# Hybrid decoder layer: Silu in one pass, attention products two steps later, another order of the first loads

## The edit

- Swish and conv gate: ScalarE's Tanh and Identity passes, and VectorE's products that made x * sigmoid(x) of them, become one Silu pass of ScalarE each; the tables of halved constants go with them. VectorE's swish loop only scales. SyncE stores swish chunk c before it waits for chunk c-1's store and reads that back.
- Attention: VectorE's reciprocal of a pair of heads goes from step 9 to 11, its scale from 12 to 14 and its two products from 14 and 15 to 15 and 16 (counted from the pair's first step). The accumulators have three pairs of buffers for two. The denominators lie on 64 partitions of 16 for 128 of 8.
- The beginning: the load of the third row tile (n = 2) waits until the first weights are in, that of the eleventh (n = 10) until the third weights are in. The second weights wait for the seventh row tile; the third and fourth then follow at once, where each waited for a row tile before.

```diff
@@ -323,6 +317,11 @@
             blk, tt = ORDER[n // 8], n % 8
             if n >= 3:
                 e.wait_ge(*s0_xn.at(n - 3))
+
+            if n == 2:
+                e.wait_ge(*kv_w_in[0].at())
+            if n == 10:
+                e.wait_ge(*kv_w_in[2].at())
             for h in range(2):
                 rows = sl(blk * TB + 2 * tt + h, 64, 16)
                 e.dma_start(out=nb["xt"][n % 3][64 * h:64 * h + 64, :], in_=xe[rows, :]
@@ -691,9 +690,7 @@
 
         def gate(c):
             e.wait_ge(*P.full(("gate", blk, c)))
-            if c:
-                e.wait_ge(*P.done(("gate", blk, c - 1)))
-            e.activation(out=gth[:], in_=pair(("gate", blk, c))[:], func=AF.Tanh, scale=0.5).then_inc(*gth_made.tick(blk, c))
+            e.activation(out=mixT[:, c, :], in_=pair(("gate", blk, c))[:], func=AF.Silu).then_inc(*P.freed(("gate", blk, c)))
 
         for c in range(8):
             if c:
@@ -708,6 +705,8 @@
                          scale=0.5).then_inc(*P.freed(("glu", blk, c)))
             if c:
                 squares(c - 1)
+        if blk == 2:
+            e.wait_ge(*h_stored.at())
         gate(0)
         gate(1)
         squares(7)
@@ -719,18 +718,13 @@
         for c in range(8):
             i = c % 2
             if c >= 2:
-                e.wait_ge(*swish_made.at(blk, c - 2))
+                e.wait_ge(*sw_stored[i].at(blk, c - 2))
             e.wait_ge(*y_scaled.at(blk, c))
             for g in range(4):
                 n = 4 * c + g
-                m = e.activation(out=lnb["th2"][i][:, g, :], in_=y[:, n, :], func=AF.Tanh, scale=vec05[:, 0, n:n + 1],
-                                 bias=vec05[:, 1, n:n + 1])
-            m.then_inc(*th2_made.tick(blk, c))
-            for g in range(4):
-                n = 4 * c + g
-                m = e.activation(out=lnb["vp"][i][:, g, :], in_=y[:, n, :], func=AF.Identity, scale=vec025[:, 0, n:n + 1],
-                                 bias=vec025[:, 1, n:n + 1])
-            m.then_inc(*vp_made.tick(blk, c))
+                m = e.activation(out=lnb["swb"][i][:, g, :], in_=y[:, n, :], func=AF.Silu, scale=vecq[:, 1, n:n + 1],
+                                 bias=vecq[:, 2, n:n + 1])
+            m.then_inc(*swish_made.tick(blk, c))
             if c < 5:
                 gate(3 + c)
 
@@ -756,11 +750,6 @@
             e.wait_ge(*taps_made.at())
         tap_weights(0)
         tap_weights(1)
-        def gated(c):
-            e.wait_ge(*gth_made.at(blk, c))
-            e.scalar_tensor_tensor(out=mixT[:, c, :], in0=gth[:], scalar=1.0, in1=pair(("gate", blk, c))[:],
-                                   op0=ALU.add, op1=ALU.mult).then_inc(*P.freed(("gate", blk, c)))
-
         for c in range(8):
             ub = cvb["ubf"][c % 2]
             if blk == 2 and c % 4 == 0:
@@ -794,12 +783,7 @@
                 taken(c - 1)
             if 1 <= c < 7:
                 tap_weights(c + 1)
-        if blk == 2:
-            e.wait_ge(*h_stored.at())
-        gated(0)
-        gated(1)
         taken(7)
-        gated(2)
         mean, rstd, tmp = lnb["mean"], lnb["rstd"], lnb["tmp"]
         e.wait_ge(*P.full(("S", blk)))
         e.wait_ge(*P.full(("Q", blk)))
@@ -822,19 +806,8 @@
                 e.wait_ge(*rstd_made.at(blk))
             e.tensor_tensor(out=yc, in0=yc, in1=each(rstd), op=ALU.mult).then_inc(*y_scaled.tick(blk, c))
 
-        scaled(0)
         for c in range(8):
-            i = c % 2
-            if c < 7:
-                scaled(c + 1)
-            e.wait_ge(*vp_made.at(blk, c))
-            e.wait_ge(*th2_made.at(blk, c))
-            if c >= 2:
-                e.wait_ge(*sw_stored.at(blk, c - 2))
-            e.scalar_tensor_tensor(out=lnb["swb"][i][:], in0=lnb["th2"][i][:], scalar=1.0, in1=lnb["vp"][i][:], op0=ALU.add,
-                                   op1=ALU.mult).then_inc(*swish_made.tick(blk, c))
-            if c < 5:
-                gated(3 + c)
+            scaled(c)
 
     def pw_dve(e, blk):
         for c in range(8):
@@ -844,7 +817,7 @@
             e.wait_ge(*P.full(key))
             for q in range(4):
                 out = mixT[:, co, :].rearrange("p (s q j) -> p q s j", q=4, j=64)[:, q]
-                m = e.scalar_tensor_tensor(out=out, in0=by_steps(pair(key)[:, 256 * q:256 * q + 256]), scalar=pwb05[:, co:co + 1],
+                m = e.scalar_tensor_tensor(out=out, in0=by_steps(pair(key)[:, 256 * q:256 * q + 256]), scalar=pwb[:, co:co + 1],
                                            in1=out, op0=ALU.add, op1=ALU.mult)
             m.then_inc(*P.freed(key))
 
@@ -863,18 +836,23 @@
             for q in range(4):
                 e.dma_start(out=us[32 * q:32 * q + 32], in_=u_s[c % 2, :, :, q, :].rearrange("g c j -> c g j")
                             ).then_inc(*(u_in[c % 2].tick(blk, c) if q == 3 else u_in[c % 2].tick(blk, c, q)))
-        for c in range(8):
-            e.wait_ge(*swish_made.at(blk, c))
-            if c >= 2:
-                e.wait_ge(*sw_in.at(blk, c - 2))
-            elif blk == 3:
-                e.wait_ge(*sw_in.at(2, c + 6))
-            e.dma_start(out=sw_s[c % 2].rearrange("q c g j -> (q c) g j"), in_=lnb["swb"][c % 2][:]).then_inc(*sw_stored.tick(blk, c))
-            e.wait_ge(*sw_stored.now())
-            for g in range(4):
-                e.dma_start(out=lnb["swT"][32 * g:32 * g + 32, c, :].rearrange("p (q j) -> p q j", q=4),
-                            in_=sw_s[c % 2, :, :, g, :].rearrange("q c j -> c q j")
-                            ).then_inc(*(sw_in.tick(blk, c) if g == 3 else sw_in.tick(blk, c, g)))
+
+        for c in range(9):
+            if c < 8:
+                e.wait_ge(*swish_made.at(blk, c))
+                if c >= 2:
+                    e.wait_ge(*sw_in.at(blk, c - 2))
+                elif blk == 3:
+                    e.wait_ge(*sw_in.at(2, c + 6))
+                e.dma_start(out=sw_s[c % 2].rearrange("q c g j -> (q c) g j"), in_=lnb["swb"][c % 2][:]
+                            ).then_inc(*sw_stored[c % 2].tick(blk, c))
+            if c:
+                b = c - 1
+                e.wait_ge(*sw_stored[b % 2].at(blk, b))
+                for g in range(4):
+                    e.dma_start(out=lnb["swT"][32 * g:32 * g + 32, b, :].rearrange("p (q j) -> p q j", q=4),
+                                in_=sw_s[b % 2, :, :, g, :].rearrange("q c j -> c q j")
+                                ).then_inc(*(sw_in.tick(blk, b) if g == 3 else sw_in.tick(blk, b, g)))
 
 
     def q_pe(e, blk):
@@ -1026,7 +1004,7 @@
                 values(k - LAG)
 
     def acc_of(hp, h):
-        return atb["acc"][hp % 2 * 2 + h]
+        return atb["acc"][hp % 3 * 2 + h]
 
     def half_of(ap, c):
 
@@ -1048,8 +1026,8 @@
             if k >= LAG and (k - LAG) % 3 == 2:
                 hp, c, _ = step_of(k - LAG)
                 key = ("o", blk, hp, 0, c)
-                if hp >= 2:
-                    e.wait_ge(*mixb_made.at(blk, hp - 2, 0))
+                if hp >= 3:
+                    e.wait_ge(*mixb_made.at(blk, hp - 3, 0))
                 e.wait_ge(*P.full(key))
                 e.copy(out=half_of(acc_of(hp, 0)[:], c), in_=bank(4).rearrange("p (s x) -> p s x", s=4)).then_inc(*P.freed(key))
             if k % 3 == 0 and k:
@@ -1064,7 +1042,7 @@
     def attn_dve(e, blk):
         if blk == 2:
             e.wait_ge(*masks_in.at())
-        for k in range(NSTEP + LAG + 8):
+        for k in range(NSTEP + LAG + 10):
             for h in range(2):
                 if k < NSTEP:
                     _, c, pat = step_of(k)
@@ -1075,24 +1053,24 @@
                 if h == 0 and LAG <= k < NSTEP + LAG and (k - LAG) % 3 == 2:
                     hp, c, _ = step_of(k - LAG)
                     key = ("o", blk, hp, 1, c)
-                    if hp >= 2:
-                        e.wait_ge(*mixb_made.at(blk, hp - 2, 1))
+                    if hp >= 3:
+                        e.wait_ge(*mixb_made.at(blk, hp - 3, 1))
                     e.wait_ge(*P.full(key))
                     e.tensor_copy(out=half_of(acc_of(hp, 1)[:], c),
                                   in_=bank(5).rearrange("p (s x) -> p s x", s=4)).then_inc(*P.freed(key))
-            if k >= 9 and (k - 9) % 6 == 0 and (k - 9) // 6 < 8:
-                hp = (k - 9) // 6
+            if k >= 11 and (k - 11) % 6 == 0 and (k - 11) // 6 < 8:
+                hp = (k - 11) // 6
                 e.wait_ge(*den_in.at(blk, hp))
                 e.reciprocal(out=atb["rden"][hp % 2][:], in_=atb["den"][hp % 2][:]).then_inc(*rden_made.tick(blk, hp))
 
-            if k >= 12 and k % 6 in (0, 2, 3):
+            if k >= 12 and k % 6 in (2, 3, 4):
                 hp, inv = (k - 12) // 6, atb["inv"]
-                if k % 6 == 0:
+                if k % 6 == 2:
                     e.wait_ge(*inv_in.at(blk, hp))
                     e.scalar_tensor_tensor(out=inv[:], in0=atb["sgb"][hp % 2][:], scalar=0.5, in1=inv[:], op0=ALU.mult,
```

(43 more changed lines are left out.)

## What the kernel has to compute

```python
h = rms_norm(x, norm_g)
z = h @ w_in                      # 2048 -> 7168 columns
a_val, a_glu, a_gate, q, k, v, b_gate = split(z)
u = a_val * sigmoid(a_glu)
u = causal_depthwise_conv(u, conv_w, conv_b)          # width 31
u = silu(layer_norm(u, conv_norm_g, conv_norm_b))     # the swish
u = u @ conv_pw_w + conv_pw_b
y_a = u * silu(a_gate)
q, k = rms_norm(q), rms_norm(k)   # per head, 16 heads of 64
o = dilated_attention_mixture(q, k, v)   # windows/dilations (128,1), (512,4), (2048,16)
y_b = o * silu(b_gate)
y = x + concat(y_a, y_b) @ w_out
```

## The kernel as it stood

| what | value |
|---|---|
| time, median of 3 (lowest to highest) | 1791.74 us (1790.47 to 1795.47) |
| the profiled execution's own time | 1777.84 us |
| span of its slowest core (core 2) | 1776.3 us |
| TensorE matmuls busy | 1612.3 us (91%) |
| VectorE busy | 690.1 us (39%) |
| ScalarE busy | 631.0 us (36%) |
| mean granted TensorE clock, core 2 | 0.975 |
| chain that ended last | PE 64%, DMA 18%, ACT 7%, DVE 5%, issue 5% |

### Its profile

One profiled execution on the slowest core, in us unless ns is written; L12 is line 12 of the kernel. 1 busy time (PEld: TensorE's weight loads), 2 busy tenths in 40 slices (PEclk: granted clock), 3 DMA queues, 4 the chain that ended last, 5 costly groups with the idle time before them and its releaser, 6 DMA issues.

```text
span 1776.3 us, 28104 instructions; the slowest of 8 cores (1750.4 to 1776.3 us)
## 1 busy us (share of the span) xinstructions
PE 1612.3 (91%) x10912; PEld 835.1 (47%) x10912; DVE 690.1 (39%) x803; ACT 631.0 (36%) x800; POOL 39.2 (2%) x39
## 2 busy tenths in 40 slices
PE   0899999999999989997999799989999898989999
PEld 0444444444444445542356564434555343656544
DVE  1442323323113325271257573133433614667521
ACT  2535435335023101183257560001113832766200
POOL 0000000000000000000000000000000000000000
PEclk9999999999999989998999899989999999999999
DMA  9994344550094171767745749991716784685694
GB/s 214 208 218 113 89 105 100 142 144 32 6 158 81 34 111 37 108 114 168 131 101 142 175 108 233 247 215 31 126 38 103 155 179 63 151 176 144 124 257 119
DMA packets 183889, 230.84 MB, mean 130 GB/s; under 512 B 40016, under 2 KB 138320, under 8 KB 179408
## 3 DMA queue, kind: packets, MB, share of 16 engines
q1 hardware_dynamic: 104096, 140.50, 30.3%
q0 software_dynamic: 68272, 71.60, 27.0%
q10 hardware_dynamic: 11392, 16.95, 2.9%
HBM read 253.80 MB, written 46.66 MB: 169 GB/s over the span
## 4 chain that ended last, share of the span: by engine, by line
PE 64%; DMA 18%; ACT 7%; DVE 5%; issue 5%; SPq 1%; ACTq 0%; DVEq 0%; POOLq 0%
PE PP L592 12%; PE PP L426 11%; PE PP L442 9%; PE PP L1192 9%; DMA wbuf<-w_in 7%; DMA sw_s<-swb 4%; PE PP L1015 4%; PE PP L980 3%; PE PP L672 3%; PE PP L889 3%; PE PP L620 3%; PE PP L999 3%; DMA den<-acc 2%; ACT pt L1046 2%; PE PP L392 1%
## 5 line engine op out<-in xcount | busy, mean ns | idle before, releaser
L592 PE MATMUL PP<-hT,wbuf 128*128 128x512 bf16 x1536 | 345.9, 387 | 15.1 <-DVE ubf L783 6.9
L592 PEld LDWEIGHTS PP<-hT,wbuf 128*128 128x128 bf16 x1536 | 152.1, 99 | 200.8 <-issue 30.9
L1046 ACT ACTIVATE pt<-PP 128x1024 bf16<-128x1024 f32 x192 | 186.0, 1021 | 150.0 <-PE PP L980 89.3
L1192 PE MATMUL PP<-wbuf,mixT 128*128 128x512 bf16 x1024 | 223.4, 381 | 6.0 <-DVE mixT L1098 6.0
L1192 PEld LDWEIGHTS PP<-wbuf,mixT 128*128 128x128 bf16 x1024 | 100.4, 98 | 128.1 <-issue 9.6
L1073 DVE TENSOR_TENSOR pt<-pt,masks 128x1024 bf16<-128x1024 bf16 x192 | 131.7, 689 | 73.2 <-ACT pt L1046 73.1
L889 PE MATMUL PP<-hT,wbuf 128*128 128x512 bf16 x512 | 122.5, 396 | 17.2 <-DVE mixT L927 17.2
L426 PE MATMUL PP<-wbuf,hTB 128*128 128x512 bf16 x512 | 116.3, 387 | 19.1 <-DMA wbuf<-w_in 19.1
L707 ACT ACTIVATE th<-PP 128x1024 f32<-128x1024 f32 x16 | 16.4, 1024 | 326.7 <-PE PP L592 326.7
L1015 PE MATMUL PP<-hT,wbuf 128*128 128x512 bf16 x512 | 129.7, 387 | 2.0 <-DVE mixT L847 2.0
L534 DVE SCALAR_TENSOR_TENSOR kTo<-PP,qkg,kln 128x1024 bf16<-128x1024 f32 x32 | 41.1, 1284 | 202.5 <-ACT kln L498 202.5
(11 more groups left out here) (93 smaller groups left out, 1581.3 us busy)
## 6 DMA issues: line engine op xcount, KB each, us to landing
wbuf<-w_in POOLq DMA_DIRECT2D x23, 2048.0 KB, 25.0
xt<-xe SPq DMA_DIRECT2D x64, 512.0 KB, 8.0
wbuf<-w_out POOLq DMA_DIRECT2D x8, 2048.0 KB, 19.9
xr<-xe SPq DMA_DIRECT2D x128, 128.0 KB, 6.1
out<-ot ACTq DMA_DIRECT2D x128, 128.0 KB, 7.1
kTw<-kT_s SPq DMA_DIRECT2D x16, 768.0 KB, 7.3
v_s<-vnat SPq DMA_DIRECT2D x8, 1056.0 KB, 11.6
vt<-v_s SPq DMA_DIRECT2D x16, 528.0 KB, 4.9
```

Of the source, the lines that this page charges most:

```text
L592: m = e.matmul(pair(key)[:, half * 512:half * 512 + 512], lhsT=wb[:, ck, (c % 4) * 128:(c % 4) * 128 + 128], rhs=hTA[:, ck, half * 512:hal ...
L1046: e.activation(out=atb["pt"][(2 * k + h) % 6][:], in_=pair(key)[:], func=AF.Exp, scale=0.125).then_inc(*P.freed(key))
L1192: m = e.matmul(bank(b), lhsT=mixT[:, c, tt * 128:(tt + 1) * 128], rhs=wb[:, c, :], start=(c == 0), stop=(c == 15))
```

## On the chip

Change in run time: +1.3%.

| | before | changed |
|---|---|---|
| median time | 1791.87 us | 1811.24 us |
| lowest to highest | 1790.47 to 1795.47 | 1809.28 to 1830.53 |
| span of the slowest core, profiled | 1776.3 us (core 2) | 1809.3 us (core 0) |
| median span of the cores, profiled | 1767.4 us | 1794.4 us |
| mean granted clock, medians of the two dies | 0.978, 0.980 | 0.966, 0.968 |

The ratio is 1.0129, with a 95% interval of 1.0084 to 1.0174: some 23 us more, where 36 less were forecast. It is the ratio of the means, which the one execution of 1830.53 us raises; the medians differ by 19 us.

What follows compares the result with a forecast made beforehand. The prediction took TensorE to bound the kernel, busy 1612 of 1776 us, with only idle time to win. Gains of 8 (beginning), 13 (swish) and 15 us (attention) sum to 36: 1791.7 - 36 = 1756 us, range 1737 to 1779.

Steps and rivals of the forecast that it cites:

- Attention: TensorE's 17.6 us wait behind accumulator copies nearly all removed by two steps more slack and a third accumulator pair: 15 us.
- The Silu passes: Swish stretch: identity pass and VectorE's products of swish and gate vanish, q projections get squares sooner; 13 us for both blocks.
- The beginning: First 52 us of waits for first weights and row tiles: holding back other loads lands first weights sooner; 8 us off.
- the strongest way to slower: Held row tiles ten to twelve start the k projection 25 us later, attention keeps its wait: 1804 us; slower given 0.07.
- The clock: Attention's first waiting stretch, granted clock 0.76: its gain was included in attention's 15 us, with no size of its own.

## Looking back

### Why the prediction was wrong

The kernel went from 1791.9 to 1811.2 us, ratio 1.0129 (1.0084 to 1.0174); 1756 us were forecast, as the sum of three gains of 8, 13 and 15 us. None of the three arrived. The largest loss is attention's two later steps, some 12 us; the new beginning costs up to 9; and the Silu passes, which should have paid 13, paid nothing (1.0010, some 2 us more) because ScalarE was made to wait for stores. These 12, 9 and 2 us add up to the measured 23, though each is uncertain by 5 us or more, and the 9 and the 2 were measured on the kernel before.

**Attention (forecast: 15 us, because two more steps of slack and a third pair of accumulators would take away TensorE's wait behind the accumulator copies).** The wait did fall, from 14.0 to 5.7 us (median of the cores), but the stage did not become shorter: 154.3 us before and 154.2 after in block 2, 155.2 and 155.8 in block 3. TensorE now waits 4.4 us there for mask products, which it did not before, and the third pair wins nothing by itself: with the steps put back and the third pair kept, the wait is 13.8 us. VectorE's wait only moved: before, it stood 27.2 us for the denominators and 23.8 for the inverses that come back (slowest core), after the change 61.5 us for the inverses. The edit put the reciprocal and the scale off by the same two steps (9 and 12 to 11 and 14). That gave more time to the denominators on their way in, but the trip from the reciprocal through DRAM to the scale kept its three steps.

The step that made the kernel slower is one that the forecast put at nothing: the end of the stage. There the two steps push the seventh pair's reciprocals from 1045 to 1053 us, behind a load of output weights that starts at 1052 us (1050 before). That round trip took 15.6 us instead of 6.5, the eighth pair's stands behind it, and the output begins its last chunk later: TensorE's wait there rose from 7.0 to 20.9 us (median of the cores), and from the end of attention to the end of the output 115.5 and 115.4 us became 122.4 and 123.9. With the steps alone put back these were 115.6 and 117.1 us and the wait 7.5, while attention itself grew by 2.0 and 0.2 us: a net of 11.4 us by the traces. By times it is 1.0060 (1.0008 to 1.0112) against 1.0129, or 12 us. These two intervals overlap, but the mean over all cores and executions says the same (1782.6 us against 1794.0), and the stage lengths show where. The layout of the denominators is not the cause, since it stayed in that run.

**The Silu passes (forecast: 13 us).** The durations were right: one pass per chunk, 589 ns per instruction as before, and VectorE's products gone. What the forecast did not read is that the old passes were also buffers. Before, ScalarE wrote two intermediate tiles and only VectorE, one stage on, waited for the stores, so ScalarE could run two chunks further. Now ScalarE writes the tile that is stored, with the same two buffers, and waits for the store of two chunks ago: 34.6 us in all on the slowest core. The first q squares stand behind the last chunk in its order, and TensorE's wait for them rose from 10.4 to 23.3 us (median of the cores) while another wait of q fell from 10.1 to 4.5. This part alone on the kernel before measured 1.0010 (0.9982 to 1.0038). With four buffers in place of two the changed kernel went from 1.0129 to 1.0003 (0.9958 to 1.0048), and its q stretches from 73.5 and 74.3 us to 62.9 and 63.2. So the mechanism of the forecast was right, and its gain was there to be had, for two buffers more: with these, and with attention's steps and the beginning as before, the kernel measured 0.9903 (0.9872 to 0.9935), 17 us faster than the kernel before. Four buffers with the old passes were not run, so how much of this the buffers would give without Silu is open.

**The beginning (forecast: 8 us).** The first projection did begin 16 us earlier (46.5 to 30.5 us, median of the cores), and the k projection 12 us later (122.0 to 133.8). The prediction named this, as the strongest way to slower, and gave it too little weight. The DMA engines were full before as well (a share of 1.03 in the first 48 us, core 2), so that bringing one transfer forward put another back here: with the hold the eleventh row tile was asked for only at 94.5 us, when the third weights had landed, and took 11.5 us to come. Without that one hold the k projection began at 128.5 us. What was left there goes with a second weight load that came late, asked for at 58 us and landed at 91 in that run, where before it was asked for at 27 and landed at 60 (core 0); TensorE waited 14.4 us for it. With only the third row tile held, and each weight load behind its row tile as before, it began at 125.7 us; there the second weights were asked for at 40 us and landed at 91 all the same (core 0), so that the hold of the third tile alone puts them back by 31 us, and not that they were asked for late. Alone on the kernel before the new beginning measured 1.0050 (1.0013 to 1.0086), 9 us. In the changed kernel, putting all of it back measured 1.0121 (1.0057 to 1.0184), hardly a gain. And with four swish buffers and the steps back, the old beginning brought the k projection 5.5 us forward against the new one without the hold of tile eleven, and gained nothing either (0.9903 against 0.9890). In the changed kernel the 11 us are still there when the convolution begins (573.2 us, and 561.5 with the old beginning), so they are made good behind it; by which waits was not found out. The price lies between 0 and 9 us.

**The sum.** With the hold of the eleventh tile gone, the steps back and four swish buffers, the kernel measured 0.9890 (0.9827 to 0.9953), some 20 us faster than before and 43 faster than the change as it stands. So no further loss, such as one that comes with a denser TensorE as such, is needed to explain the outcome.

**The clock.** The forecast took the clock as a part of attention's gain. The mean granted clock fell instead, from 0.978 and 0.980 to 0.966 and 0.968 (medians of the two dies), and by stretches it falls where the new waits are: 0.82 from 94 to 132 us, where TensorE was busy for 21.6 of 38 us (changed kernel, core 0), while the kernel before had 1.00 from 51 to 132 us (core 2). The records hold only two levels, 1.2 and 2.4 GHz, and the lower one follows a stretch of waiting: in the changed kernel TensorE had just waited 5.1 us when its clock fell at 102.0 us, for 13.7 us. The 1.00 of the first 48 us of the kernel before says nothing, since its first record is at 51.0 us: its first v matmuls start 0.43 us apart up to 50.8 us and 0.21 us apart from 51.1, so until then the clock was at the lower level. A part of the fall of the mean is therefore only that the changed kernel's records begin earlier (33.7 us, core 0). The Trainium skill (TensorE: Matmul & The Clock Gate, Part 1: The HAM clock gate) says that the default state is throttled and activity releases the throttle; the trace agrees, with those first matmuls. A wait is thus paid for once more after its end. The runs did not measure this share by itself.

### What to carry to other kernels

When an intermediate pass is removed, count the buffers that go with it: the engine that now writes the final tile inherits the wait for that tile's consumer, here a DMA store. Before moving work later on an in-order engine, follow the last iteration to the end of the stage, where no slack is left and the next stage's loads begin; and see that the delay falls between the two points that need it, since here the beginning and the end of a round trip moved together. Where the DMA engines are already full, as here, an earlier arrival of one transfer can be a later one of another, so judge it by the last transfer that the stage needs.

### What the runs showed of the hardware

The small round trip through DRAM depends on what else is in flight: the 8 KB store of reciprocals landed in 1.86 us when no weight load was under way and in 6.13 us beside one, and the broadcast back in 4.3 and 8.7 us (changed kernel, core 0, eighth and seventh pair; the load was under way from 1051.7 to 1069.1 us). The Trainium skill (DMA: Bandwidth & Descriptors, Issuing engines are not separate DMA queues) says that DMAs of all issuing engines run on the same 16 DMA engines and interleave; these numbers agree, with the store issued by SyncE and the load by GpSimd.
